# Hybrid block on 8 cores: recurrence gates issued amid the key products, its root amid the compression, half of the values' projection and one output product amid the attention units

## The chip, the cores and the metric

One Trainium2 chip; the kernel runs on all 8 of its cores at once. The metric is the device time of one execution in microseconds, that of the slowest core. Each core computes 64 of the 512 rows of the output and reads nothing from the others. A core has five engines that run side by side and wait for one another through semaphores: TensorE (PE) multiplies, VectorE (DVE) and ScalarE (ACT) work element by element, GpSimd (POOL) fills masks, SyncE (SP) issues the transfers.

## The reference

One layer for x of 512 by 1024 in float32, cut to what matters here:

```python
mod = silu(c) @ w_ada + b_ada; shift, scale, gate = split(mod, 3)
h = rms_norm(x, norm_g) * (1 + scale) + shift
proj = h @ w_in                      # x_lru, z_lru, q, k/v of three branches, gate_logits, z_nsa
# recurrence
xc = causal_depthwise_conv(x_lru, 4 taps)
r, i = sigmoid(xc @ w_a + b_a), sigmoid(xc @ w_x + b_x)      # 8 blocks of 64
log_a = -8 * r * softplus(-lam); a = exp(log_a)
u = sqrt(-expm1(2 * log_a)) * (i * xc)
h_lru = scan(h = a * h_prev + u)
y_lru = rms_norm(h_lru, g_out_lru) * silu(z_lru)
# attention: keys and queries get rms_norm; compressed keys and values go through gelu(flat @ w1) @ w2
o_nsa = g0 * compressed + g1 * selected + g2 * window        # 8 heads, 2 key heads
y_nsa = rms_norm(o_nsa, g_out_nsa) * silu(z_nsa)
out = x + gate * (concat(y_lru, y_nsa) @ w_out)
```

With 512 positions all blocks are selected, so the selected and the window branch are both causal softmax attention over all keys.

## The kernel before, in words

Every engine has its program written out by hand, in the order in which it runs; nothing is scheduled by a planner. An instruction behind a wait on its engine waits too.

**Stage 1** (`phase_a`) builds h in a high and a low part (two float32r numbers for one float32) for all 512 rows, channel group by channel group, and multiplies it by the weights of the recurrence's input and of the compression's input. VectorE sets its pace.

**Stage 2** is TensorE's: `own_project` for the queries (two halves of 16 products), `kv_high` and `kv_low` for keys and values. A call `kv_high(t, half, s)` is 8 products for one group of 128 rows, `kv_low` is 4; `half` is the half of the 1024 channels, s = 0 are the keys, s = 1 the values. Between them stand `gates_of(ct)`, 4 groups of products of the recurrence's two gates, whose results ScalarE takes from one pair of PSUM banks (`rg_act(ct)`: one tanh of 128x512 and two of 64x512), so that group ct + 1 waits for ct's tanh. ScalarE then makes the decay (`decay(ct)`: an exponential, a tanh and a square), VectorE the input gate. `hidden` is the compression's first layer, 64 products. `keys_turned` and `queries_turned` transpose the normalised keys and queries; their reciprocal roots are computed by VectorE in 11 small steps (`rsqrt`), with no table of ScalarE.

**Stage 3** is the attention: 8 units u (head pair and branch). For each, `scores(u)` (TensorE), `add_bias(u)` (VectorE: adds the bias, takes the row's minimum), `prob(u)` (ScalarE: exponential), `factor(u)` (VectorE: reciprocal of the sum, scaling), `turn(u)` (TensorE: four transposes), `pt_copy(u)` (ScalarE), `values(u)` (TensorE). Buffers are two or three deep. Between the units stand `z_project` (4 halves), the compression's second layer and its own small attention (`compressed_keys`, `compressed_low`, `compressed_scores`, ...), the output gate's sum (`gate_acc`, 8 operations of 128x1024 on VectorE), and the rest of the recurrence: `lru_factor`, one square root of 128x2048 on ScalarE, `lru_input`, four scans. The square root's table is another one than that of exp and tanh, so ScalarE loads a table before it and one after it.

**The tail**: `out_project(0)` multiplies the recurrence's half by w_out, `out_project(CT)` the attention's half; both halves are scaled, added to x and stored.

SyncE issues the weights in the order of `ITEMS`, each into a slot of `ITEM_SLOTS`, and waits for what the slot held before (`slot_wait`); all else on that queue stands behind such a wait.

## Time and profile before

| | us |
|---|---|
| time, median of 3 runs (lowest, highest) | 156.4 (156.38, 158.02) |
| time of the profiled execution | 157.2 |
| its span, slowest core (core 3) | 155.4 |
| spans of the 8 cores | 151.2 to 155.4 |
| PE busy, of 155.4 | 135.8 (87%) |
| weight loads busy | 100.0 (64%) |
| DVE busy | 119.4 (77%) |
| ACT busy | 74.8 (48%) |

The span runs from a core's first instruction to its last; the profiled execution took 1.8 us more than the span of its slowest core. The profile is that of core 3 where no other core is named. PE's busy time is modelled at its ends, since products overlap. "Granted clock" is the share of TensorE's full clock of 2.4 GHz: 1.0, or 0.5 for 1.2 GHz.

### The profile page before, as it was taken

The numbers are of one execution on the slowest core, as the hardware profiler recorded it, in microseconds if no ns is written. First come the engines' busy times: TensorE is split into PE (matmuls) and PEld (weight loads), VectorE is DVE, ScalarE is ACT, GpSimd is POOL, SyncE is SP. The second block draws the span as 40 slices with busy tenths as digits, with TensorE's granted clock in tenths as the row PEclk, the third lists the DMA queues.
The fourth block names the chain that finished last, engine by engine and source line by source line (L and its number), as shares of the span: only waits on it lengthen the run. The fifth ranks groups of instructions, "written<-read, shape, count | busy, mean of one in ns | idle before, by whom it ended". The sixth has DMA issues, their size and how long they took to land.

```text
span 155.4 us, 2428 instructions; the slowest of 8 cores (151.2 to 155.4 us)
## 1 busy us (share of the span) xinstructions
PE 135.8 (87%) x918; PEld 100.0 (64%) x918; DVE 119.4 (77%) x260; ACT 74.8 (48%) x125; POOL 6.6 (4%) x19
## 2 busy tenths in 40 slices
PE   2749639999999889999999999999894989999970
PEld 1149627788777667899776856866463666885410
DVE  1386979999999994999992489978967999961231
ACT  3493241234431265860156799798495344435200
POOL 4000000000000012700000000000000000000000
PEclk9999999999999999999999999999999955558999
DMA  4999999999999959999997000199999994100002
GB/s 99 208 286 337 336 333 328 287 345 336 304 325 348 340 202 289 299 294 332 321 363 327 2 4 0 42 297 289 306 331 314 333 380 167 46 4 0 0 0 70
DMA packets 6223, 35.83 MB, mean 231 GB/s; under 512 B 706, under 2 KB 962, under 8 KB 2884
## 3 DMA queue, kind: packets, MB, share of 16 engines
q1 hardware_dynamic: 6130, 35.55, 71.7%
q8 instruction: 7, 0.11, 0.3%
q10 hardware_dynamic: 82, 0.14, 0.2%
q14 instruction: 4, 0.03, 0.1%
HBM read 35.42 MB, written 0.26 MB: 230 GB/s over the span
## 4 chain that ended last, share of the span: by engine, by line
PE 45%; DVE 33%; DMA 7%; ACT 6%; issue 6%; SPq 1%; DVEq 0%
DVE raw L659 12%; DMA xc<-x_t 7%; DVE a_lo L676 5%; PE ps L1008 5%; PE ps L1018 5%; PE ps L1212 5%; PE ps L1079 5%; PE ps L1009 4%; DVE h_hl L681 3%; PE ps L979 3%; PE ps L1187 3%; PE ps L1176 3%; PE ps L1056 3%; PE ps L996 2%; PE ps L1196 2%
## 5 line engine op out<-in xcount | busy, mean ns | idle before, releaser
L979 PE MATMUL ps<-h_hl,a_hi 128*128 128x512 f32 x96 | 32.1, 417 | 3.8 <-DVE h_hl L681 3.8
L979 PEld LDWEIGHTS ps<-h_hl,a_hi 128*128 128x128 f32 x96 | 19.0, 202 | 9.5 <-issue 3.1
L659 DVE CUSTOM_DVE_ANT_0 raw<-raw,c_b,xc 128x1024 f32<-128x1024 f32 x16 | 19.9, 1279 | 0.0
L979 PE MATMUL ps<-h_hl,a_lo 128*128 128x512 f32 x48 | 19.7, 410 | 0.0
L405 ACT ACTIVATE h_hl<-xc,mod 128x512 fp32r<-128x512 f32 x8 | 5.8, 725 | 23.8 <-DVE xc L669 23.8
L1008 PE MATMUL ps<-hi,h_hl 128*128 128x256 f32 x64 | 16.0, 289 | 0.1
L1009 PE MATMUL ps<-hi,h_hl 128*128 128x256 f32 x64 | 15.6, 282 | 0.0
L1008 PEld LDWEIGHTS ps<-hi,h_hl 128*128 128x128 f32 x64 | 12.2, 191 | 2.2 <-issue 2.2
L1009 PEld LDWEIGHTS ps<-hi,h_hl 128*128 128x128 f32 x64 | 12.3, 191 | 0.0
L503 ACT ACTIVATE sc_sb<-sc_sb,negmax 128x512 f32<-128x512 f32 x8 | 5.8, 720 | 12.2 <-DVE negmax L883 12.2
L996 PE MATMUL ps<-raw,h_own 128*64 128x256 f32 x96 | 11.6, 384 | 0.0
L979 PEld LDWEIGHTS ps<-h_hl,a_lo 128*128 128x128 f32 x48 | 9.6, 200 | 2.3
L1196 PEld LDWEIGHTS ps<-pt,v_sb 128*64 128x64 f32 x128 | 6.0, 179 | 6.9 <-ACT pt L509 5.1
L748 DVE SCALAR_TENSOR_TENSOR gacc<-raw,c_silu,gacc 128x1024 f32<-128x1024 f32 x8 | 10.2, 1276 | 0.1
L963 PEld LDWEIGHTS ps<-ones,sq_sum 128*128 128x128 f32 x32 | 7.0, 329 | 4.8 <-DVE sq_sum L598 4.8
L963 PE MATMUL ps<-ones,sq_sum 128*128 128x1 f32 x32 | 7.2, 354 | 3.1 <-DVE sq_sum L598 3.1
L1196 PE MATMUL ps<-pt,v_sb 128*64 128x64 f32 x128 | 7.2, 274 | 2.9 <-ACT pt L509 2.9
L1018 PEld LDWEIGHTS ps<-raw_lo,h_hl 128*128 128x128 f32 x64 | 8.2, 192 | 1.6 <-issue 1.6
L1018 PE MATMUL ps<-raw_lo,h_hl 128*128 128x256 f32 x64 | 9.0, 286 | 0.0
L1176 PE MATMUL ps<-k_st,q_st 64*128 64x512 f32 x24 | 8.8, 484 | 0.1
L996 PEld LDWEIGHTS ps<-raw,h_own 128*64 128x64 f32 x96 | 6.4, 137 | 3.3 <-issue 0.7
L716 DVE SCALAR_TENSOR_TENSOR lru_h<-lru_x,xc,lru_h 128x512 f32<-128x512 f32 x12 | 8.1, 746 | 0.1
(201 smaller groups left out, 243.2 us busy)
## 6 DMA issues: line engine op xcount, KB each, us to landing
raw<-w_p SPq DMA_DIRECT2D x12, 1024.0 KB, 15.6
raw<-ada SPq DMA_DIRECT2D x8, 1024.0 KB, 15.5
w<-w SPq DMA_DIRECT2D x2, 2048.0 KB, 14.9
raw<-gate_w SPq DMA_DIRECT2D x4, 1024.0 KB, 14.0
a_raw<-w_a SPq DMA_DIRECT2D x8, 384.0 KB, 16.1
xc<-x_t SPq DMA_DIRECT2D x3, 512.0 KB, 8.7
xc<-x_t SPq DMA_DIRECT2D x1, 568.0 KB, 5.4
bd<-w_rg SPq DMA_DIRECT2D x1, 256.0 KB, 10.1
```

Source lines behind the costliest of these rows:

```text
L659: v.tensor_tensor_reduce(out=r[:, part], in0=r[:, part], in1=c_b[:], scale=0.5, scalar=b_col[:, part, k:k + 1], op0=ALU.mult, op1=ALU.add, ...
L676: v.tensor_tensor(a_lo[k % A_HL][:], a_raw[k % A_RAW][:], a_hi[k % A_HL][:].bitcast(F32), ALU.subtract).then_inc(a_lo_ready, 1)
L716: v.scalar_tensor_tensor(out=lru_h[:, ct, :], in0=lru_x[:, ct, i:i + S], scalar=cols_a[:, ct, R_CW + i:R_CW + i + 1], in1=lru_h[:, ct, :], ...
L748: ins = v.scalar_tensor_tensor(out=gacc[:], in0=r[:, j, :], scalar=c_silu[:, k:k + 1], in1=gacc[:], op0=ALU.mult, op1=ALU.add)
L963: last = mm(bank(B_SS)[:, 64 + t:65 + t], sq_sum[:, n, t * P:(t + 1) * P], ones[:, 0:1], start=(n == 0 and t == 0), stop=(n == 3 and t == ...
L979: last = mm(dst, w[k % A_HL][:, cols], a[:, k, :], start=(k == 0 and n == 0), stop=(k == KC - 1 and n == 2))
L996: last = mm(ps[e * OWN:e * OWN + OWN, dst[0], dst[1]:dst[1] + 256], h_own[:, k, :], w_own(p0 + half)[:, kk, e * 256:e * 256 + 256], start= ...
L1008: mm(dst, h_lo[:, k, tok], w_hi(p)[:, kk, cols], start=(k == 0 and t % 2 == 0), stop=False)
L1009: mm(dst, h_hi[:, k, tok], w_hi(p)[:, kk, cols], start=False, stop=False)
L1018: last = mm(dst, h_hi[:, k, t * P:(t + 1) * P], w_lo(p)[:, kk, s * 256:(s + 1) * 256], start=False, stop=(k == KC - 1 and t % 2 == 1))
L1176: last = mm(bank(B_S[u % 2]), q_st[rows, qp, a % 2, :], k_st[rows, b, kp, :], start=(n == 0), stop=(n == 2))
L1196: last = mm(ps[e * HD:e * HD + HD, B_O, a * OWN:(a + 1) * OWN], v_sb[:, b, a // 2, kt, :], pt[u % 2][:, kt, e * HD:e * HD + HD], start=(u ...
```

## The change

The order of the work changes on all engines but GpSimd; two computations change their form.

- Recurrence: group 0 of the gates' products now stands amid the high products of keys and values of the first half, the other groups follow there; `conv(0)` and `conv(2)` run back to back. The square in `decay` is gone: with d = a, the kernel used (1 + d^2) times a tanh under the root, and now uses (1 + d) times the root of a tanh of half the argument. So ScalarE takes the root of the tanh (`lru_root`, two of 128x2x512) before VectorE multiplies, and both roots stand ahead of the attention units, between the squares of the keys.
- The reciprocal roots of keys and queries are taken by ScalarE's square root in the same table's stay and one reciprocal of VectorE.
- `hidden` is cut in two halves of 32 products, with the transposes between them.
- The values' second half (4 calls of `value_keys`, each 8 high and 4 low products) moves behind the first scores; `out_project(0)` moves from the tail to before `turn(7)`.
- Transfers: the second half of the queries' weights goes into a slot that is free early, ahead of the second half of keys and values; `bd`, the gates' weights, follows that; gate weights and z weights change places.

Cut to its core:

```diff
-ITEMS = [("ada", k) for k in range(KC)] + [("w", 0), ("w", 1), ("w", 3), ("w", 2), ("w1", 0), ("w1", 1), ("gate", 0), ("gate", 1),
-                                           ("w", 4), ("w", 5), ("gate", 2), ("w", 6), ("w", 7), ("gate", 3), ("w", 8), ("w", 9), ("w", 10), ("w", 11)]
+ITEMS = [("ada", k) for k in range(KC)] + [("w", 0), ("w", 1), ("w", 2), ("w", 3), ("w1", 0), ("w1", 1), ("gate", 0), ("w", 4),
+                                           ("w", 5), ("gate", 1), ("w", 6), ("w", 7), ("gate", 2), ("gate", 3), ("w", 8), ("w", 9), ("w", 10), ("w", 11)]
...
-ITEM_SLOTS = [(k % 4,) for k in range(KC)] + [(0,), (10,), (1,), (5,), (2, 3), (11, 12), (10,), (0,),
-                                              (8,), (2,), (3,), (11,), (12,), (10,), (0,), (1,), (9,), (6,)]
+ITEM_SLOTS = [(k % 4,) for k in range(KC)] + [(0,), (10,), (15,), (1,), (2, 3), (11, 12), (10,), (0,),
+                                              (8,), (10,), (2,), (3,), (11,), (12,), (10,), (1,), (9,), (6,)]
...
@@ -273,7 +273,7 @@
         elif slot in (4, 5):
             eng.wait_ge(a_lo_ready, KC)
         elif slot == 15:
-            eng.wait_ge(one_less_a2, 2)
+            eng.wait_ge(x_sqsum, 4)
...
+            if (kind, p) == ("w", PKV[1]):
+                sp.dma_start(bd[:], bd_dram).then_inc(bd_in, 16)
...
-        hi(PKV[1])
...
+        hi(PKV[1])
...
@@ -473,29 +471,40 @@
 
             act.wait_ge(ix_ready, ct + 1)
             sc.activation(lru_d[:, ct, :], lru_c[:, ct, :], ACT.Exp, scale=n4sp[:, ct:ct + 1], bias=n4sp[:, ct:ct + 1]).then_inc(a_ready, 1)
-            sc.activation(lru_x[:, ct, 0:S], lru_c[:, ct, :], ACT.Tanh, scale=p4sp[:, ct:ct + 1], bias=p4sp[:, ct:ct + 1]).then_inc(a_ready, 1)
-            act.wait_ge(a_ready, 3 * ct + 2)
-            sc.activation(lru_c[:, ct, :], lru_d[:, ct, :], ACT.Square).then_inc(a_ready, 1)
+            sc.activation(lru_x[:, ct, 0:S], lru_c[:, ct, :], ACT.Tanh, scale=p2sp[:, ct:ct + 1], bias=p2sp[:, ct:ct + 1]).then_inc(a_ready, 1)
+
+        def lru_root(n):
+
+            act.wait_ge(a_ready, 4 * (n + 1))
+            two = slice(2 * n, 2 * n + 2)
+            sc.activation(lru_x[:, two, 0:S], lru_x[:, two, 0:S], ACT.Sqrt, scale=0.25).then_inc(sqrt_ready, 1)
 
         rg_act(0)
         rg_act(1)
+        decay(0)
+        rg_act(2)
+        decay(1)
+        rg_act(3)
+        act.wait_ge(g24_mm, 1)
+        sc.activation(gates[:], bank(B_G24)[:, 256:256 + NG // 2].rearrange("p (r h) -> p r h", r=NBR), ACT.Tanh, scale=0.5).then_inc(g24_tanh, 1)
+        decay(2)
         key_squares(0)
-        rg_act(2)
+        decay(3)
+        sc.activation(root[:, 2:3], eps[:], ACT.Sqrt).then_inc(rs_root, 1)
+        lru_root(0)
         key_squares(1)
-        decay(0)
-        rg_act(3)
-        decay(1)
-        decay(2)
-        gelu_square()
+        act.wait_ge(k_sum, 3)
+        sc.activation(rs[:], ss[:], ACT.Sqrt, scale=1.0 / HD, bias=eps[:, 0:1]).then_inc(rs_kq, 1)
+        lru_root(1)
+        sc.activation(root[:, 3:4], eps[:], ACT.Exp).then_inc(rs_root, 1)
         for b in range(2):
             act.wait_ge(kt_mm, b + 1)
             sc.activation(k_st[:, b, 0, :], bank(B_KT[b]), ACT.Identity, scale=gk[:, b:b + 1]).then_inc(k_hi, 1)
         act.wait_ge(qt_mm, 1)
...
@@ -513,40 +522,37 @@
             sc.activation(z_raw[n][:], bank(B_Z)[:, n * 256:n * 256 + 256], ACT.Copy).then_inc(z_out, 1)
 
         prob(0)
+        prob(1)
+        value_rows(0)
+        pt_copy(0)
         hidden_copy()
-        prob(1)
+        prob(2)
+        value_rows(1)
         act.wait_ge(kc_mm, 1)
         sc.activation(kc_m[:], bank(B_CK)[:, 256:256 + CW], ACT.Square, scale=0.5).then_inc(kc_sq, 1)
-        decay(3)
-        pt_copy(0)
+        pt_copy(1)
+        prob(3)
         z_copy(0)
-        prob(2)
-        pt_copy(1)
-        sc.activation(root[:, 2:3], eps[:], ACT.Sqrt).then_inc(rs_root, 1)
-        act.wait_ge(one_less_a2, 2)
-        sc.activation(lru_c[:], lru_c[:], ACT.Sqrt, scale=0.25).then_inc(sqrt_ready, 1)
-        sc.activation(root[:, 3:4], eps[:], ACT.Exp).then_inc(rs_root, 1)
+        pt_copy(2)
+        prob(4)
         act.wait_ge(kc_full, 1)
         sc.activation(kc_st[:, 0, :], kc_f[:], ACT.Copy).then_inc(kc_hi, 1)
-        prob(3)
...
+        v.tensor_reduce(ss[:, 4 * T:], q_sqs[:], AX.X, ALU.add).then_inc(k_sum, 1)
+        input_gate(3)
+        gate_acc(0)
         key_sum(0)
-        input_gate(2)
         key_sum(1)
-        dve.wait_ge(k_sum, 2)
-        link(v.tensor_scalar(ss[:], ss[:], 1.0 / HD, EPS, ALU.mult, ALU.add))
-        rsqrt(rs[:], ss[:], nt[:])
+        dve.wait_ge(rs_kq, 1)
+        link(v.reciprocal(rs[:], rs[:]))
...
-            dve.wait_ge(a_ready, 6 * (n + 1))
+            dve.wait_ge(sqrt_ready, n + 1)
             two = slice(2 * n, 2 * n + 2)
-            v.scalar_tensor_tensor(out=lru_c[:, two], in0=lru_c[:, two], scalar=1.0, in1=lru_x[:, two, 0:S], op0=ALU.add,
-                                   op1=ALU.mult).then_inc(one_less_a2, 1)
-
-        gate_acc(0)
-        gate_acc(1, (0,))
+            v.scalar_tensor_tensor(out=lru_c[:, two], in0=lru_d[:, two], scalar=1.0, in1=lru_x[:, two, 0:S], op0=ALU.add,
+                                   op1=ALU.mult).then_inc(lru_fac, 1)
+
+        lru_factor(0)
...
+        gelu_mult()
         factor(0)
         factor(1)
+        lru_input()
+        add_bias(2)
+        gate_acc(1, (0,))
+        factor(2)
         gate_acc(1, (1,))
+        add_bias(3)
...
-        add_bias(2)
-        lru_factor(1)
-        factor(2)
+        factor(3)
+        lru_scan(0, 1)
+        add_bias(4)
...
+        own_project((B_Q, 0), PQ)
...
+        pe.wait_ge(hi_done, 1)
+        pe.wait_ge(lru_x_ready, 2)
+        for t in range(T):
+            kv_high(t, 0, 0)
+        pe.wait_ge(lru_x_ready, CT)
+        kv_high(0, 0, 1)
         gates_of(0)
+        kv_high(1, 0, 1)
+        kv_high(2, 0, 1)
+        gates_of(1)
+        kv_high(3, 0, 1)
+        for t in range(3):
+            kv_low(t, 0, 0)
+        gates_of(2)
+        kv_low(3, 0, 0)
+        for t in range(T):
+            kv_low(t, 0, 1)
+        gates_of(3)
+        branch_gates()
         pe.wait_ge(hi_done, 2)
...
-        hidden()
+        hidden(range(8))
+        keys_turned()
         queries_turned()
-        keys_turned()
-        for t in range(2, T):
+        hidden(range(8, 16))
+
+        def value_keys(t):
...
@@ -1221,44 +1236,50 @@
 
         scores(0)
         scores(1)
+        value_keys(0)
+        value_keys(1)
+        scores(2)
+        turn(0)
         hidden_turned()
+        value_keys(2)
+        value_keys(3)
+        compressed_keys()
         z_project(0, (0,))
-        compressed_keys()
-        turn(0)
         compressed_squares()
+        turn(1)
+        values(0)
+        scores(3)
         z_project(0, (1,))
-        scores(2)
-        values(0)
-        turn(1)
-        scores(3)
+        turn(2)
         values(1)
-        turn(2)
+        scores(4)
         z_project(1, (0,))
-        scores(4)
+        turn(3)
         values(2)
-        z_project(1, (1,))
-        turn(3)
         compressed_scores()
         scores(5)
+        z_project(1, (1,))
+        turn(4)
         values(3)
-        turn(4)
         scores(6)
-        values(4)
-        turn(5)
-        scores(7)
-        values(5)
-        compressed_values()
-        turn(6)
         z_turn(1)
         z_turn(0)
-        values(6)
+        turn(5)
+        values(4)
+        compressed_values()
+        scores(7)
         pe.wait_ge(l_sq, 1)
         pe.wait_ge(cs_sub, 1)
         token_squares(320, B_LSS, l_ss)
+        turn(6)
+        values(5)
+        pe.wait_ge(biased, UNITS)
+        pe.wait_ge(yl_ready, 1)
+        out_project(0, B_OUTL)
...
-        pe.wait_ge(yl_ready, 1)
-        out_project(0, B_OUTL)
```


**ScalarE, where the recurrence's gates begin, before.** `g24_mm` is the branch gates' product, `rg_mm` the recurrence gates' products.

```order
L415 ACTIVATE lru_h<-lru_x,xc 128x512 x3
L449 ACT_TABLE_LOAD
L449 ACTIVATE gates<-ps 128x12 [waits g24_mm]
L451 ACTIVATE q_sqs<-ps 128x256 [waits piece_done]
L455 ACTIVATE lru_c<-ps,hb 128x512 [waits rg_mm,lam_step,cols_ready]
```

**The same place in the changed kernel.**

```order
L414 ACTIVATE lru_h<-lru_x,xc 128x512 x3
L369 ACTIVATE hi_104<-raw_64 128x2048 [waits raw_in1]
L449 ACTIVATE q_sqs<-ps 128x256 [waits piece_done]
L453 ACT_TABLE_LOAD [waits rg_mm,lam_step]
L453 ACTIVATE lru_c<-ps,hb 128x512 [waits cols_ready]
```

The table load stood before the wait for a product; now it stands behind the wait for the first gate's product.

**TensorE, the first units, before.** L1176 is scores, L1117 the hidden layer turned, L996 half of a z projection, L1187 a unit's probabilities turned, L1196 a unit's values, L1132 and L1138 the compressed keys.

```order
L1176 MATMUL ps<-k_st,q_st 128x512 x6
L1117 MATMUL ps<-ident,gl_h 128x128 x2
L996 MATMUL ps<-raw_71,h_own 64x256 x8
L1132 MATMUL ps<-gl_g,w_sb 64x32 x4
L1187 MATMUL ps<-ident,sc_sb_123 128x128 x4
L1138 MATMUL ps<-kc_m,blocks 128x32
L996 MATMUL ps<-raw_65,h_own 64x256 x8
L1176 MATMUL ps<-k_st,q_st 128x512 x3
```

**The same units in the changed kernel**, from the third scores on; L1189 is scores, L1200 turned, L1130 the hidden layer turned, L1018, L1019 and L1028 the values' products, L1145 and L1151 the compressed keys, L1006 a z projection, L1211 values.

```order
L1189 MATMUL ps<-k_st,q_st 128x512 x3
L1200 MATMUL ps<-ident,sc_sb_123 128x128 x4
L1130 MATMUL ps<-ident,gl_h 128x128 x2
L1018 MATMUL ps<-hi_104,h_hl 128x256
L1019 MATMUL ps<-hi_104,h_hl 128x256
...
L1028 MATMUL ps<-raw_lo_80,h_hl 128x256 x4
L1145 MATMUL ps<-gl_g,w_sb 64x32 x4
L1006 MATMUL ps<-raw_63,h_own 64x256 x8
L1151 MATMUL ps<-kc_m,blocks 128x32
L1200 MATMUL ps<-ident,sc_sb_124 128x128 x4
L1211 MATMUL ps<-pt_141,v_sb 64x64 x8
L1189 MATMUL ps<-k_st,q_st 128x512 x3
```

Four calls of `value_keys` (two of them before these rows) now stand between the first scores and the first values.

## Rows read from the trace of the kernel before

**Rows 1.** The page: granted TensorE clock in 40 slices of the span, in tenths.

```profile
PEclk9999999999999999999999999999999955558999
```

**Rows 2.** Spans and mean granted clock: core 0, and the slowest core 3.

```profile
core 0: 152.3 us, clock 0.988
...
core 3: 155.4 us, clock 0.944
```

**Rows 3.** Stretches of core 3: bounds and length, busy time by engine, PE clock, DMA.

```profile
115.00:120.00 5.00, 2.90 (x33) 1.72 (x31) 2.37 (x6) 3.77 (x7) 0.00 (x0) 1.00 1.00 315
```

**Rows 4.** Timeline, ACT of core 3: start, length, engine, line, operation; the root.

```profile
112.68 1.28 ACT L525 ACT_TABLE_LOAD   x1
...
114.08 1.90 ACT L527 ACTIVATE lru_c<-lru_c 128x2048 f32<-128x2048 f32 x1
116.00 1.28 ACT L528 ACT_TABLE_LOAD   x1
```

**Rows 5.** Timeline, TensorE of core 3: the product after that wait.

```profile
118.85 0.69 PE L1196 MATMUL ps<-pt,v_sb 128*64 128x64 f32 x16 [2.10 <-ACT pt L509]
```

**Rows 6.** Timeline, TensorE of core 0: one step at half clock, two at full.

```profile
119.46 2.86 PE L996 MATMUL ps<-raw,h_own 128*64 128x256 f32 x16
...
125.91 0.66 PE L1187 MATMUL ps<-ident,sc_sb 128*128 128x128 f32 x4
126.50 0.96 PE L1176 MATMUL ps<-k_st,q_st 64*128 64x512 f32 x3
```

**Rows 7.** Timeline, TensorE of core 3: three steps at half clock.

```profile
129.43 1.12 PE L1187 MATMUL ps<-ident,sc_sb 128*128 128x128 f32 x4
130.47 1.65 PE L1176 MATMUL ps<-k_st,q_st 64*128 64x512 f32 x3
132.05 1.12 PE L1196 MATMUL ps<-pt,v_sb 128*64 128x64 f32 x16
```

**Rows 8.** Timeline, TensorE of core 3: from the projections to the first scores.

```profile
60.80 1.95 PE L996 MATMUL ps<-raw,h_own 128*64 128x256 f32 x16
...
77.36 0.64 PE L1056 MATMUL ps<-lru_h,bd 64*64 64x512 f32 x1
...
90.82 7.13 PE L1079 MATMUL ps<-w,cmp_x 128*62 128x256 f32 x64
...
102.16 1.66 PE L1176 MATMUL ps<-k_st,q_st 64*128 64x512 f32 x6
```

**Rows 9.** Chain of waits, core 3: start, length, what; 32 small products in a row.

```profile
70.78 3.84 PE ps L1018 x32
```

**Rows 10.** Timeline, ScalarE of core 3: one gate, one exponential.

```profile
78.58 0.69 ACT L455 ACTIVATE lru_c<-ps,hb 128x512 f32<-128x512 f32 x1 [0.72 <-PE ps L1057]
79.30 1.39 ACT L459 ACTIVATE lru_d<-ps,hb 64x512 f32<-64x512 f32 x2
...
93.15 0.81 ACT L475 ACTIVATE lru_d<-lru_c,n4sp 128x512 f32<-128x512 f32 x1
```

**Rows 11.** Timeline, VectorE of core 3: reciprocal roots of keys and queries, and their use.

```profile
89.88 0.18 DVE L576 TENSOR_SCALAR nt<-ss 128x20 int32<-128x20 int32 x1
...
92.22 1.29 DVE L785 TENSOR_TENSOR kn<-ps,rs 128x512 f32<-128x512 f32 x2
```

**Rows 12.** Timeline, VectorE of core 3: compressed keys, first and last; a factor; two scans.

```profile
107.57 0.18 DVE L839 TENSOR_SCALAR kc_r<-ps 128x32 f32<-128x32 f32 x1
...
110.47 0.25 DVE L842 SCALAR_TENSOR_TENSOR kc_f<-ps,gk,kc_r 128x32 f32<-128x32 f32 x1
...
120.46 0.55 DVE L890 TENSOR_SCALAR sc_sb<-sc_sb,fac,gates 128x512 f32<-128x512 f32 x1
...
122.73 2.33 DVE L835 TENSOR_TENSOR_SCAN lru_h<-lru_d,lru_c 128x512 f32<-128x512 f32 x2
```

**Rows 13.** Timeline, TensorE of core 3: the two output products.

```profile
143.02 3.65 PE L1212 MATMUL ps<-raw,y 128*64 128x512 f32 x16
...
146.94 3.63 PE L1212 MATMUL ps<-raw,y 128*64 128x512 f32 x16
```

211 lines of the change are left out of this document (92 added, 119 removed).

## The prediction

> **What bounds the kernel now.** I read the page's clock line first: TensorE runs at full clock up to some 124 us and then at half of it for about 17 us of the last stretch [rows 1]. The cores differ in just that: core 0, at a mean clock of 0.988, ends at 152.3 us, core 3, at 0.944, at 155.4 [rows 2]. So 3.1 us of the slowest core are the price of the longer stretch at 1.2 GHz. Ahead of it, between 115 and 120 us, TensorE was busy for only 2.90 of 5 us [rows 3]. ScalarE's timeline says why: a table load, the square root of 1.90 us and a second table load stand in one row between two units [rows 4], and the next values' products wait 2.10 us for a copy that stands behind them [rows 5].
>
> From 60.8 to 102.2 us TensorE works almost without a pause: that is stage 2, and its length is the sum of its products [rows 8]. From the first scores (102.2) to the second output product (which starts at 146.9 and is followed by products only [rows 13]) the three engines hand work to one another, and the waits are many and short.
>
> **The change, part by part**, against core 3's span of 155.4 us. Durations are at full clock unless I say otherwise.
>
> 1. *The root leaves the units.* Two loads (2 x 1.28) and 1.90 us of ScalarE go, and the wait of 2.10 with them [rows 4, 5]. They come back in stage 2, as two loads and twice 0.95.
>
> 2. *The first gate.* TensorE now does both query projections (2 x 1.9 from 60.8), five high groups of 8 products (0.12 each by the 32 that took 3.84: 0.96 a group) and gate group 0 (about 1.0), then two more high groups: it is ready for group 1 at 60.8 + 3.8 + 4.8 + 1.0 + 1.9 = 72.4 [rows 8, 9]. ScalarE's first tanh came 1.2 us after the first gate product (77.36 to 78.58), and a group's three take 0.69 + 1.39 = 2.1 us [rows 8, 10]. Products at 69.5, tanh possible at 70.7; but the table load now stands behind that very wait and adds 1.28: tanh from 72.0 to 74.1. Group 1 waits for it, on TensorE's queue ahead of everything: **+1.8**. Without the load in that place it would be 0.4.
>  How dear is a load? The rows have 1.28, and the next work starts at once (the root ends at 115.98, the load starts at 116.00) [rows 4]. The Trainium skill (ScalarE: Activation LUTs, What ACT_TABLE_LOAD costs) puts a drain of about 1.38 us beside each load of about 1.28. No such gap stands in the rows, so I take 1.28; by the page this place and the next would cost 2.8 us more in all.
>
> 3. *The keys' chain.* From group 1's products (74.1 to 75.3) ScalarE has this without a gap: three more groups of gates (3 x 2.1), four decays at two passes each (4 x 1.5, the exponential being 0.81 [rows 10]), the branch gates 0.2, two squares of keys 1.2, a load 1.3, one root 1.0, two small ones 0.2. That is 16.2: 91.6. VectorE's sum (0.7), ScalarE's small root 0.3, a reciprocal 0.2 and the keys' scaling 1.3 lead to 94.1. The old 11 steps took 2.3 (89.88 to 92.22) [rows 11]; they go from VectorE, but the path is now ScalarE's. TensorE meanwhile, from 74.2: three gate groups 3.1, one high and eight low groups 4.8, branch gates 1.0, keys of half 1 (48 products) 5.8, half of the hidden layer (7.1/2 [rows 8]) 3.5 = 92.4. So the transposes wait: **+1.7**. Work behind it (32 products, 3.5 us) then covers ScalarE's second load and VectorE's low parts.
>
> 4. *Values moved.* 4 x 12 products x 0.12 = 5.8 us leave the path to the first scores and come back between them. Sum for the first scores: 102.2 - 5.8 + 1.8 + 1.7 = 99.9.
>
> 5. *The units.* TensorE's work there, each step by the distance to the next: 8 turns at 0.59, 8 scores at about 0.88, 8 values at about 0.61 (16.6; turns to scores is 125.91 to 126.50 [rows 6]), 4 half projections at 1.9, two output products at 3.55 (start to end 3.65 [rows 13]) and the small ones, some 6.8 (estimated from their timeline): 38.1 us. On core 3 the stretch took 150.7 - 102.2 = 48.5, so 10.4 were waits and slow clock. In the changed kernel it is 38.1 + 5.8 = 43.9, and these waits by my count:
>  - The compressed keys' chain. VectorE starts it after `add_bias(3)`: 0.7, then 14 steps from 107.57 to 110.7 = 3.1, factor 0.75, two scans 2.33, `add_bias(4)` 0.7 [rows 12]; ScalarE's `prob(4)` 0.8 stands ahead of the small copy 0.2, then the low part 0.3: 8.9. TensorE has, from the same scores, two half projections, two turns, two values, one score: 7.1. Wait **1.9**, where the page had none.
>  - `turn(6)` waits for a factor behind the z gain: **0.9**.
>  - The tail. Before, `out_project(0)` (143.02 to 146.6) stood between the attention's sum and the second one and hid VectorE's product, ScalarE's square and the sum of squares [rows 13]. Moved ahead, it hides nothing: **1.0** of bare wait after the sum.
>  - Hops: 0.2.
>  Sum 4.0; 99.9 + 43.9 + 4.0 = 147.8 against 150.7: **-2.9** at full clock all the way.
>
> 6. *The clock.* TensorE has 5.8 us more of dense products in the units, but after `values(2)` comes the wait of 1.9, much as the 2.10 came before the fall of the clock on core 3 [rows 3, 5]. I expect one short fall, of the kind that core 0 had. On core 0 a half projection took 2.86 instead of 1.95 and values 1.12 instead of 0.69 [rows 5 to 7]: 0.9 + 0.4 = **+1.3**. Bounds: 0 if the clock holds (rival B), 4.9 for a long fall (rival A).
>
> 7. *Hidden.* Transfers: the order changes, not the bytes; the first wait for one, keys' half 1, has its cover in the moved conversion (by my count ScalarE does it from 65.8, and its product is wanted at 83). The later arrival of z and output weights is covered by the same queue: they were waited for by none. If that cover is gone, a 1 MB transfer costs some 3 us each. The four squares less (4 x 0.63) free ScalarE, which nobody waits for in the units. The gate sums (8 x 1.28) move later on VectorE and reach the product of `gacc` with 0.3 to spare.
>
> Sum: -2.9 + 1.3 = -1.6. The profiled execution took 157.2, 0.8 more than the median of 156.4; I hold the 1.8 around the span and take the difference from the median: **154.8 us**.
>
> **Rivals.** I call 1% (1.6 us) what a measurement of this kernel can tell from no change.
>
> - *A, slower: the long fall.* The slowest of 8 cores counts, and one long fall is enough. It cost core 3 only 3.1 us, as its TensorE had waits to give. In the changed order it has next to none. Units at 1.2 GHz: turn 1.04 for 0.59, scores 1.58 for 0.88 (130.47 to 132.05), values about 1.05 for 0.61 [rows 6, 7]. Three turns, three values, two scores, half of an output product and the small ones between come to 1.4 + 1.3 + 1.4 + 1.8 + 0.9 = 6.8, less the waits of 1.9 that they fill: 4.9. Time 156.4 - 2.9 + 4.9 = **158.4**. It decides from some 10 us at half clock (break-even at 2.9). For it: the same low work as before [rows 3]. Against: a dense z projection behind the expected fall, as on core 0 [rows 6], and the output product now before `turn(7)`. Chance 0.18.
> - *B, the clock holds.* No wait in the units over 2 us, 5.8 us of products more: 156.4 - 2.9 = **153.5**. With the waits of part 5 at half of my count, 151.6. Chance 0.20.
> - *C, stage 2 costs more.* If what follows a load starts later than the 1.28 in each of the two places, or VectorE's longer queue (compression's stack, bias, two gate sums ahead of `key_sum`) makes the keys later by another 2 us, the first scores come at 101.9 to 102.7: **157.1**, no change. Chance 0.15. The Trainium skill's drain of part 2 would act in this way and make it 157.6; the rows so far speak against it.
> - *D, nothing decides:* the waits only change places and the slowest core's clock stays as it was: 156.4. Chance 0.05.
>
> **Numbers.** My forecast has 0.42; its own range is 153.6 to 156.2. Faster by over 1% is below 154.8: B 0.20, half of the forecast 0.22, in all 0.42, and 0.03 from C's luck, 0.45. Slower by over 1% is above 158.0: A 0.17, C 0.05, in all 0.22. The rest, 0.33, is within 1%. The range goes from 152.6, half way to B's lower end, to 158.8, just past A, and leaves out some 2 in 10: B with fewer waits, and A with C.
>
> **What will show it.** ScalarE: a table load directly before the first gate tanh, and TensorE idle about 1.8 us before gate group 1; idle about 1.7 us before the first key transpose, released by VectorE's scaling. First scores near 99.9. In the units no table load, a wait of 1 to 2.5 us before the 12 products of 32 columns, and no wait over 2.5 us elsewhere. The clock line: one slice near 0.5 where now stand three. Bare wait of about 1 us before the last output product. I am wrong if the first scores stay above 101, if the wait before the compressed scores is over 3 us, or if the slowest core keeps over 10 us at half clock.

## The result and the profile after

The changed kernel takes 158.2 us (median of 20 runs, 156.65 to 160.34), the kernel before on the same chip 156.88 (20 runs). The ratio is 1.010, with a 95% interval of 1.007 to 1.013: **slower by 1%**, where I had forecast 1% faster. A second comparison on another chip gave 1.0102 [1.0052, 1.0151]. Here and below a time is the median of all executions, while a ratio leaves out those in which one die (four of the cores) ran over 1% longer than the other at a lower clock, and those over 1.5% above the fastest of the same kernel. The profiled execution of the changed kernel took 157.93 us, 1.7 more than its span of 156.2.

The page of the changed kernel (slowest core 2), the line that answers to [rows 1]:

```profile
PEclk9999999999999999999999999999999759999779
```

In place of one long fall there are two shorter ones: 6.8 us from 122.7 on, and 3.4 us from 146.6 on. The spans and mean clocks of its cores, against [rows 2]:

```profile
core 0: 153.7 us, clock 0.978
...
core 2: 156.2 us, clock 0.967
core 3: 153.5 us, clock 0.978
...
core 5: 156.1 us, clock 0.949
core 6: 156.1 us, clock 0.967
```

The slowest core is at 0.967, a better clock than the 0.944 of [rows 2], and yet it is slower. That is the riddle of this case.

Both slowest cores begin the query projection at about the same time (60.7 and 60.8), so instants can be compared. Timeline of ScalarE, core 2 (start, length, engine, line, operation, in brackets the idle time and its releaser), against [rows 10]:

```profile
70.47 1.28 ACT L453 ACT_TABLE_LOAD   x1 [2.77 <-PE ps L1060]
71.77 0.69 ACT L453 ACTIVATE lru_c<-ps,hb 128x512 f32<-128x512 f32 x1
```

TensorE of the same core, from the second gate group to the last product; it answers to [rows 8] and [rows 13]:

```profile
74.01 0.61 PE L1059 MATMUL ps<-lru_h,bd 64*64 64x512 f32 x1 [1.55 <-ACT lru_d L457]
...
94.17 1.09 PE L1070 MATMUL ps<-ident,kn 128*128 128x128 f32 x8 [1.26 <-DVE kn L797]
...
99.01 1.66 PE L1189 MATMUL ps<-k_st,q_st 64*128 64x512 f32 x6
...
121.28 1.95 PE L1169 MATMUL ps<-kc_st,q_st 64*128 64x32 f32 x12 [1.50 <-DVE kc_st L857]
123.07 1.62 PE L1189 MATMUL ps<-k_st,q_st 64*128 64x512 f32 x3
124.63 3.68 PE L1006 MATMUL ps<-raw,h_own 128*64 128x256 f32 x16
...
145.60 0.63 PE L1234 MATMUL ps<-ones,y_sq 128*64 128x1 f32 x16 [1.50 <-ACT y_sq L564]
146.09 5.33 PE L1227 MATMUL ps<-raw,y 128*64 128x512 f32 x16
```

First scores come at 99.01 (102.16 before). From there it goes worse than forecast. L1169 is the compressed scores, L1006 a half projection, L1234 the squares of the attention sum, L1227 an output product. The half projection of 124.63 takes 3.68 in place of 1.95, the last output product 5.33 in place of 3.63. Both lie in stretches at 1.2 GHz. The first fall came behind a wait of 1.50 and a row of small products; the second behind the bare wait of 1.50 after the attention sum.

**How the riddle resolves.** I cut every profiled execution at two marks that each core has: the start of the query projection, and the first scores. The first distance is the same on all cores of a kernel: 41.2 us before (41.4 on one core), 38.3 after. The second, from the first scores to the end of the last product, varies with the clock. Views of stretches over that distance (bounds, right within 0.1 us, and length, busy time of TensorE, weight loads, VectorE, ScalarE and GpSimd, granted clock, transfers). The kernel before, run again, cores 6, 3 and 2:

```profile
99.99:145.75 45.76, 39.53 (x368) 24.48 (x368) 33.58 (x80) 23.93 (x54) 0.00 (x0) 0.96 0.58 189
...
101.59:147.41 45.82, 41.88 (x368) 26.48 (x368) 33.47 (x80) 24.21 (x54) 0.00 (x0) 0.89 0.61 200
...
100.79:147.55 46.76, 43.76 (x368) 27.52 (x368) 33.77 (x80) 24.32 (x54) 0.00 (x0) 0.85 0.57 186
```

The kernel before in its first profile, core 3, the slowest:

```profile
102.16:150.57 48.41, 45.03 (x368) 28.76 (x368) 33.66 (x80) 24.37 (x55) 0.00 (x0) 0.82 0.59 189
```

The changed kernel, run again, cores 3, 7 and 2:

```profile
97.63:146.78 49.15, 45.47 (x418) 29.89 (x416) 34.60 (x82) 18.54 (x45) 0.00 (x0) 0.97 0.55 177
...
99.03:149.90 50.87, 47.26 (x418) 30.45 (x416) 34.47 (x82) 18.54 (x45) 0.00 (x0) 0.93 0.54 171
...
99.13:151.54 52.41, 48.76 (x418) 31.20 (x416) 34.60 (x82) 18.52 (x45) 0.00 (x0) 0.90 0.52 166
```

Before, 4.2 us more of TensorE's busy time (39.53 to 43.76) lengthen the stretch by 1.0: its idle time shrinks from 6.2 to 3.0 us. After, 3.3 us more lengthen it by 3.3: its idle time stays at 3.6 to 3.7 on these three cores (3.4 to 3.6 on the others). Call *lost* the length times what is missing of the granted clock: 6.8 us at half clock lose 3.4. The changed kernel lost 4.1 us per core in its two profiled executions, the kernel before 5.0.

So it loses less, and pays nearly all of it. Against 47.6, the length of its stretch on a core that lost nothing (from experiment 6, where added products fill one wait and move nothing else), it pays 0.91 to 0.96 us for each us lost at half clock, and 0.78 and 0.86 on the two cores that also ran at 0.81 of the clock. No core of the kernel before was without a loss. Its cores that lost 1.7 us took 45.7; from there, 3.4 us more lost cost 0.1 to 0.2, 5.1 more cost 1.1, and 6.8 more (core 3) cost 2.7: about 0.05, 0.2 and 0.4 for each.

### The profile page after: what moved, and what is told of

It reads as the page before. It is cut to its first block, busy times and chain, and to the rows that moved or that the text cites. A ratio compares the mean times of both kernels' runs of the same rounds, so it can differ in the third digit from the quotient of the medians.

```text
span 156.2 us, 2412 instructions; the slowest of 8 cores (153.5 to 156.2 us)
## 1 busy us (share of the span) xinstructions
PE 133.6 (86%) x918; PEld 96.4 (62%) x918; DVE 117.6 (75%) x249; ACT 72.6 (47%) x123; POOL 4.8 (3%) x19
## 4 chain that ended last, share of the span: by engine, by line
PE 45%; DVE 31%; ACT 8%; DMA 7%; issue 6%; SPq 1%; DVEq 0%; ACTq 0%
DVE raw L665 12%; DMA xc<-x_t 7%; PE ps L1006 6%; PE ps L1227 6%; DVE a_lo L682 5%; PE ps L1028 4%; PE ps L1018 4%; PE ps L1189 4%; PE ps L1019 4%; DVE h_hl L687 3%; PE ps L989 3%; PE ps L1059 3%; PE ps L1081 2%; PE ps L1200 2%; PE ps L1211 2%
## 5 line engine op out<-in xcount | busy, mean ns | idle before, releaser
L989 PEld LDWEIGHTS ps<-h_hl,a_hi 128*128 128x128 f32 x96 | 18.6, 199 | 10.2 <-DVE a_lo L682 3.4
L1018 PE MATMUL ps<-hi,h_hl 128*128 128x256 f32 x64 | 16.4, 292 | 0.0
L1019 PE MATMUL ps<-hi,h_hl 128*128 128x256 f32 x64 | 15.8, 282 | 0.0
L1018 PEld LDWEIGHTS ps<-hi,h_hl 128*128 128x128 f32 x64 | 12.2, 191 | 2.4 <-issue 2.4
L1006 PE MATMUL ps<-raw,h_own 128*64 128x256 f32 x96 | 13.2, 426 | 0.0
L1019 PEld LDWEIGHTS ps<-hi,h_hl 128*128 128x128 f32 x64 | 12.2, 191 | 0.0
L1006 PEld LDWEIGHTS ps<-raw,h_own 128*64 128x64 f32 x96 | 7.2, 151 | 5.1 <-issue 2.9
L895 DVE CUSTOM_DVE_ANT_0 sc_sb<-ps,bias 128x512 f32<-128x512 f32 x8 | 5.4, 684 | 6.5 <-PE ps L1189 6.5
L746 DVE SCALAR_TENSOR_TENSOR gacc<-raw,c_silu,gacc 128x1024 f32<-128x1024 f32 x8 | 10.2, 1280 | 0.1
L1028 PE MATMUL ps<-raw_lo,h_hl 128*128 128x256 f32 x64 | 9.4, 284 | 0.0
L1227 PE MATMUL ps<-raw,y 128*64 128x512 f32 x32 | 8.9, 711 | 0.0
L1028 PEld LDWEIGHTS ps<-raw_lo,h_hl 128*128 128x128 f32 x64 | 8.4, 192 | 0.8 <-issue 0.8
L518 ACT ACTIVATE pt<-ps 128x512 f32<-128x512 f32 x8 | 4.7, 591 | 7.3 <-PE ps L1200 7.3
L1189 PE MATMUL ps<-k_st,q_st 64*128 64x512 f32 x24 | 8.1, 452 | 0.0
```

The costliest lines, as they stand in the source:

```text
L746: ins = v.scalar_tensor_tensor(out=gacc[:], in0=r[:, j, :], scalar=c_silu[:, k:k + 1], in1=gacc[:], op0=ALU.mult, op1=ALU.add)
L989: last = mm(dst, w[k % A_HL][:, cols], a[:, k, :], start=(k == 0 and n == 0), stop=(k == KC - 1 and n == 2))
L1006: last = mm(ps[e * OWN:e * OWN + OWN, dst[0], dst[1]:dst[1] + 256], h_own[:, k, :], w_own(p0 + half)[:, kk, e * 256:e * 256 + 256], start= ...
L1018: mm(dst, h_lo[:, k, tok], w_hi(p)[:, kk, cols], start=(k == 0 and t % 2 == 0), stop=False)
L1019: mm(dst, h_hi[:, k, tok], w_hi(p)[:, kk, cols], start=False, stop=False)
L1028: last = mm(dst, h_hi[:, k, t * P:(t + 1) * P], w_lo(p)[:, kk, s * 256:(s + 1) * 256], start=False, stop=(k == KC - 1 and t % 2 == 1))
```

## The experiments

All ratios are to the kernel before in the same comparison. A is the distance from the query projection to the first scores; B, from the first scores to the end of the last product, stands by the time lost: nothing, about 1.7 us, about 3.4. A dash: no core of the profiled executions lost that much. The kernel before took 45.8 to 45.9 where it lost 5.1, 46.8 at 6.8 and 48.4 at 8.5; the changed kernel 52.4 at 5.1.

| kernel | time, us | ratio [95%] | A | B, lost 0 | B, 1.7 | B, 3.4 |
|---|---|---|---|---|---|---|
| before_again | 155.8 | 0.999 [0.996, 1.002] | 41.2 | - | 45.7 | - |
| after_again | 158.08 | 1.010 [1.005, 1.015] | 38.3 | - | 49.15 | 50.9 |
| outback | 157.8 | 1.013 [1.010, 1.017] | 38.3 | 48.95 | 50.5 | 52.1 |
| swap | 156.62 | 1.0055 [1.003, 1.008] | 38.3 | - | 48.4 | 50.0 |
| split | 155.97 | 0.998 [0.994, 1.0025] | 38.3 | 46.6 | 48.2 | 49.8 |
| tailfill_2 | 158.14 | 1.0085 [1.004, 1.013] | 38.3 | - | 50.2 | 51.8 |
| tailfill3 | 157.13 | 1.010 [1.004, 1.016] | 38.3 | 47.7 | 49.3 | 50.8 |
| tailfill3_2 | 157.73 | 1.005 [1.000, 1.010] | 38.3 | - | 49.4 | 50.8 |
| midfill | 158.15 | 1.010 [1.004, 1.016] | 38.3 | 47.6 | 49.2 | 50.8 |
| split_kc_2 | 153.75 | 0.984 [0.980, 0.9885] | 38.3 | 46.1 | 46.6 to 47.6 | 49.1 |
| split_warm_2 | 155.15 | 0.993 [0.988, 0.998] | 37.0 | - | 48.2 | 49.7 |
| split_keysq | 154.64 | 0.995 [0.991, 1.000] | 37.5 | 46.6 | 48.2 | 49.8 |
| split_all_2 | 151.49 | 0.969 [0.965, 0.9735] | 36.1 | 46.1 | 46.6 to 47.5 | 48.3 to 49.1 |
| best | 149.22 | 0.961 [0.9565, 0.965] | 36.1 | 45.1 | 46.0 | - |

My theory 1: the order of the changed kernel is as short as forecast at full clock, but it has no slack for a fall of the clock, and its bare tail invites one more. The rivals: the order itself is longer (theory 2), or VectorE is the limit (theory 3).

**1. The kernel before, again.**

> The kernel before, once more, for its cores. Theory 1 (the new order is shorter at full clock, but lies bare to a fall of TensorE's clock): the spans of this kernel's cores hang little on their granted clock, some 3 us between cores at 0.94 and at 0.99 as in its first profile (152.3 and 152.7 at 0.988, 153.6 to 155.4 at 0.943), and none comes below 151.5. Theory 2 (the new order is longer at any clock, the falls cost both kernels alike): its cores at 0.98 and more come out near 150, as those of the changed kernel do (149.7 to 151.7 at 0.99).

The view of stretches above shows the small dependence on the clock. But three cores (150.4, 150.7 and 151.3) are under the bound of 151.5 that I had named; that part missed, and theory 2 has some truth: where both have lost 1.7 us, the order after is the longer one, 38.3 + 49.15 = 87.5 against 86.9. Whether it is shorter where neither loses anything no run shows, as the kernel before lost 1.7 us or more on all 16 cores. What theory 1 rests on came out: 10.2 us at half clock on core 3 cost 0.1 us more than 3.4 us on core 6.

**2. The recurrence's output product back behind the attention sum.**

```
-        pe.wait_ge(biased, UNITS)
-        pe.wait_ge(yl_ready, 1)
-        out_project(0, B_OUTL)
         turn(7)
...
+        pe.wait_ge(biased, UNITS)
+        pe.wait_ge(yl_ready, 1)
+        out_project(0, B_OUTL)
         pe.wait_ge(o_sq, 1)
```

> The changed kernel with the output product of the recurrence's half put back behind the attention sum. Theory 1 (in the changed kernel thin work and a bare wait after the attention sum let the clock fall late, and the last output product takes 5.2 us in place of 3.6): no half-clock stretch after 140 us, the last 32 columns-of-512 product takes 3.6 again, but the order itself costs at full clock: TensorE idles over 1 us ahead of turn 7, the attention sum ends 0.5 to 1 earlier, and 3.6 of product lie behind it in place of 1.5 of wait; cores at 0.99 come out at 150.5 to 151.5, the time is within 0.5 of the changed kernel's 158.2. Theory 2 (the order of the tail is at fault, not the clock): the time falls by over 1 us, to 157 or less, also on cores of the same granted clock.

No half-clock stretch touches the last product on any of 8 cores (it did on 5 of 8 in both executions of the changed kernel), and it takes 3.63 everywhere. But B without loss is 48.95 against 47.6. TensorE of core 6 shows why: the first wait stands in the changed kernel too (0.56), the waits of 1.19 and 1.39 the product had covered.

```profile
131.41 0.66 PE L1200 MATMUL ps<-ident,sc_sb 128*128 128x128 f32 x4 [0.55 <-DVE sc_sb L902]
...
133.87 0.66 PE L1200 MATMUL ps<-ident,sc_sb 128*128 128x128 f32 x4 [1.19 <-DVE sc_sb L902]
...
137.77 1.08 PE L1281 MATMUL ps<-gacc,ones 128*64 128x512 f32 x4 [1.39 <-DVE gacc L746]
```

Theory 1's two halves hold and nearly cancel: 1.013 beside 1.010, the time 0.4 under 158.2. The cost in order is larger than it had said: the core without a loss spans 152.1, where it had 150.5 to 151.5 for cores at 0.99. So the move of this product alone is shown neither as the loss nor as a gain.

**3. Scores 5 ahead of the compressed scores.**

```
-        compressed_scores()
         scores(5)
+        compressed_scores()
```

> The changed kernel with scores 5 ahead of the compressed scores on TensorE. Theory 1 (TensorE's 1.50 us of wait for the compressed keys at 119.8 us costs its length, and the half-clock fall that begins at 120.6 to 124.6 on all eight cores comes after it and costs 1.7 to 3.4 more): the wait goes, scores 5 fill it, the fall comes later or is shorter, granted clock 0.98 or more on most cores, time 155 to 157. Theory 2 (the fall comes at its time whatever TensorE does there): the wait goes and the fall stays, 157 to 158. Theory 3 (VectorE sets this stretch through its scans, the wait is only slack): the wait turns up again ahead of turn 4 or turn 5, no change.

TensorE of core 0:

```profile
120.72 1.98 PE L1169 MATMUL ps<-kc_st,q_st 64*128 64x32 f32 x12 [0.61 <-DVE kc_st L857]
```

The wait shrank from 1.50 to 0.61 and B by 0.75 to 0.9. It did not come back further on, so theory 3 (VectorE as the limit) is out for this wait. The time, 156.62, is in theory 1's range, but its clock is not: the first fall stayed on all eight cores, 3.4 us on six and 6.8 on two (6.8 on four of eight in both executions of the changed kernel), and one core was at 0.98 or more where it had most.

**4. The last output product begun before the squares.**

```
+        pe.wait_ge(yn_ready, 1)
+        out_project(CT, B_OUTN, (0, 1))
         pe.wait_ge(o_sq, 1)
         pe.wait_ge(z_ready, 2)
         token_squares(64, B_OSS, o_ss)
-        pe.wait_ge(yn_ready, 1)
-        out_project(CT, B_OUTN)
+        out_project(CT, B_OUTN, (2, 3))
```

> The changed kernel with the last output product begun as soon as y is ready, its token squares set between its first and second half. Theory 1 (the tail's path is attention sum, y, square on ScalarE, squares on TensorE, product, and ScalarE's table load ahead of the square is on it): 0.95 to 1.4 us less at the same clock, and the late half-clock stretch, which then meets the same work, stays; time 157.0 to 157.4. Rival (the root behind the squares ends last when it starts later): no change or up to 0.5 more. Rival (the shorter wait keeps the clock up): 155.5 to 156.5.

155.97: the second rival's range. TensorE of core 4, which had lost 3.4 us further up:

```profile
144.47 1.94 PE L1227 MATMUL ps<-raw,y 128*64 128x512 f32 x8 [0.55 <-DVE y L942]
146.24 0.58 PE L1235 MATMUL ps<-ones,y_sq 128*64 128x1 f32 x16
146.68 1.92 PE L1227 MATMUL ps<-raw,y 128*64 128x512 f32 x8
```

The wait is 0.55 in place of 1.50, B without loss is 1.0 shorter (46.6), as theory 1 had it. Against theory 1, which let the late half-clock stretch stay, no core has one in the product.

**5. Filling the bare wait.** Theory 1 says that the late fall costs by itself. To take away the fall and leave the order, I repeated some of the recurrence's output products into a free bank in that wait; nothing reads them.

```
+        for n in range(6):          # tailfill3: range(3)
+            half = n % 2
+            mm(ps[half * OWN:..., B_PT[1], :], y[:, n // 2, :],
+               w_own(PO + half)[:, n // 2, :], start=True, stop=True)
         pe.wait_ge(o_sq, 1)
```

> The changed kernel with six products of 512 columns (64 wide, 0.22 us each) repeated into a free bank while TensorE waits 1.5 us for ScalarE's square of the attention sum; their results are not read. Theory 1 (the bare wait behind thin products lets the clock fall late, and the fall costs 1.7 us on the last output product): the order and the instant at which the last product may start are unchanged, yet no half-clock stretch begins after 142 us, and the time is 1 to 2 us under the changed kernel's: 156.3 to 157.2. Theory 2 (what the split version gained over the changed kernel, 2.2 us, came from starting the product 1.0 to 1.5 us earlier alone): the late falls stay or their absence is worth nothing, 158 to 158.5.

In this comparison the cores of every kernel, that before too, mostly stood at 0.81 of the clock from some 31 us on, so its times (167.69, ratio 1.003) say nothing on falls at full clock.

> The kernel of tailfill once more, since every run of that comparison, those of the kernel before too, fell on cores held at 0.81 of the clock for nearly the whole span. Theory 1 (the bare wait lets the clock fall late): no fall after 142 us in the changed kernel with six filling products, 156.3 to 157.2 where the kernel before has 156.3. Theory 2: late falls stay or cost nothing, 158 to 158.5.

Each filling product took 0.45 us and not the 0.22 that I wrote, so six of them outlasted the wait and put the last product off by 1.0 us. No fall to half clock came in it, but 158.14 (1.0085) is theory 2's range. The delay of 1.0 hides what the missing fall may have given, so this run does not decide.

> The changed kernel with three filling products of 512 columns (0.45 us each, 1.35 in all) in the wait of 1.5 us behind the attention sum. The last output product starts at the same instant as in the changed kernel. Theory 1 (late falls cost by themselves): none begins after 142 us, the last product takes 3.6 on all cores, 1.0 to 1.5 us less than the changed kernel, 0.999 to 1.004 of the kernel before. Theory 2 (only the start of the product counts): 1.008 to 1.012 of the kernel before, as the changed kernel (1.010) and the first filler (1.0085).

Core 5, late in the order:

```profile
143.89 1.93 PE L1298 MATMUL ps<-raw,y 128*64 128x512 f32 x6
...
146.09 3.63 PE L1227 MATMUL ps<-raw,y 128*64 128x512 f32 x15
```

The product starts at the instant of the changed kernel (146.09) and takes 3.63 in place of 5.33. Yet the ratio was theory 2's, 1.010. The two had run on different chips, so they ran side by side:

> The changed kernel once more, on the chip that tailfill3_2 runs on. Both theories: 1.007 to 1.013 of the kernel before; late falls on four cores or more of the profiled execution; spans that grow by 1.2 to 1.5 us for each 0.01 of granted clock, where those of the kernel before grow by 0.5.

> The kernel of tailfill3, side by side with the changed kernel. Theory 1 (the late fall is worth its 1.7 us on the core that has it, and the slowest core often has it): 0.5 to 1.5 us under after_again. Theory 2 (the slowest core is set by the first, longer fall, and the late one falls on others): within 0.4 of after_again.

The pattern of after_again came as expected: the late fall on 5 of 8 cores and, over the executions that the ratio counts, 1.3 us of span for 0.01 of mean clock, beside 0.4 for the kernel before. The mean clock counts the time after TensorE's last product too, where a fall costs nothing; B by the time lost is the better measure. tailfill3_2 stood at 1.005 against 1.010, some 0.8 us less, in theory 1's range. But the intervals overlap, and the medians of all executions lie only 0.35 us apart (157.73 and 158.08), which is theory 2's range. Taken together, the late fall came only where the wait is bare: half clock in the last product on 20 of 32 cores there, on none of 80 where the wait is covered, filled or shortened (profiled executions of the kernels in the table and of the first of the changed kernel). What the fall costs on the core that has it is plain, 1.7 us. On the slowest of eight it came to between 0 and 0.8 us; that it is worth anything there is not shown.

**6. Filling the wait for the compressed keys.**

```
+        pe.wait_ge(biased, 4)
+        for n in range(6):
+            mm(bank(B_S[1]), q_st[0:HD, 0, 0, :], k_st[0:HD, 1, 0, :], start=True, stop=True)
         compressed_scores()
```

> The changed kernel with six products of 512 columns (scores 5's own operands, into the bank that scores 5 overwrites) in TensorE's wait for the compressed keys. Theory 1 (the first fall answers that wait): the instants of the order are unchanged at full clock, but the fall at 120.6 to 124.6 goes on most cores or is 3.4 us on all, 156 to 157. Theory 2 (the fall answers the thin products of turns, values and compressed scores, or the time since the start, and not this wait): six to eight cores still fall there, 157.5 to 158.5.

The wait is gone and the later instants are the same at full clock. 158.15 (1.010) is theory 2's range, and the first fall came on seven of eight cores, though 3.4 us long on all seven, which was theory 1's second case. The mean clock over all its runs, 0.970, is that of the changed kernel (0.971 and 0.968). So this wait alone does not bring the first fall; whether it makes it longer, and what brings it, stay open. Its core 3 had no loss at all and gives B at full clock: 47.6.

**7. The compressed keys earlier**, on the split version.

```
-        prob(4)
         act.wait_ge(kc_full, 1)
         sc.activation(kc_st[:, 0, :], kc_f[:], ACT.Copy).then_inc(kc_hi, 1)
+        prob(4)
...
         factor(3)
+        compressed_low()
         lru_scan(0, 1)
         add_bias(4)
-        compressed_low()
```

> The split version (155.97) with the compressed keys' copy ahead of prob 4 on ScalarE and their low part ahead of the scans on VectorE. Theory 1 (TensorE's wait of 1.50 for the compressed keys is on the path, and the fall that follows it costs more where it is long): the wait is gone, 1.0 to 1.5 us less, half-clock stretches of 3.4 us at most, 154.0 to 155.0. Rival (VectorE sets the stretch through the scans and scores 5 to 7's biases): the wait turns up ahead of turn 4 to 6, and the time stays within 0.5 of 155.97.

> The kernel of split_kc once more on a chip whose clock is not held down. In the first comparison it stood at 0.9855 of the kernel before. If its parts are worth the same at full clock: 0.98 to 0.985 of the kernel before, 153.5 to 154.2 where that has 156.5. If the gain was one of the held clock: 0.995, as the split version.

0.9855 where most cores stood at 0.81 of the clock, 0.984 where they did not: 153.75. The compressed scores come 1.6 us sooner, but without loss B falls only by 0.5, for a wait that was 0.55 has grown; core 0:

```profile
130.63 0.66 PE L1200 MATMUL ps<-ident,sc_sb 128*128 128x128 f32 x4 [1.59 <-DVE sc_sb L902]
```

Theory 1 and its rival each have part: two thirds of the wait moved on to turn 6. That wait takes up part of a fall that comes ahead of it: on the cores that fell at 121 to 123 us, idle time is 1.2 in place of 2.2 and B 46.6 to 46.7, 0.5 for 1.7 lost; on the core that fell at 131, behind the wait, B is 47.55. So one kernel shows a small and a large price. The rest of the gain goes with the time lost, 1.3 us per core in place of 2.4, in one profiled execution of each.

**8. The table load ahead of the gate**, on the split version.

```
+        sc.activation(warm[:], eps[:], ACT.Tanh).then_inc(rs_warm, 1)
         rg_act(0)
```

> The split version with one hyperbolic tangent of a single column on ScalarE ahead of the wait for the first gate's product, so that the table load of 1.28 us stands in ScalarE's idle time. If the prediction's second step holds (the load stands between the first gate's product and its first tangent and costs TensorE its length): TensorE's wait ahead of the second gate group (1.55) falls to 0.3, keys and first scores come 1.2 to 1.3 us earlier, and the time is 1.0 to 1.3 less, 154.7 to 155.0. Rival (TensorE waits further on for VectorE's gates or for ScalarE's chain of keys as long as before, so that the step was paid in slack): first scores within 0.4 of 99.0, no change.

> The kernel of split_warm on a chip whose clock is not held down. If step 2 cost its length: 1.0 to 1.3 us less than the split version (0.998 of the kernel before), so 0.990 to 0.992; key transposes at 92.9 in place of 94.1. If it was paid in slack: 0.996 to 1.0.

ScalarE, then TensorE, of core 2:

```profile
67.48 1.28 ACT L485 ACT_TABLE_LOAD   x1
68.77 0.20 ACT L485 ACTIVATE warm<-eps 128x1 f32<-128x1 f32 x1
70.17 0.69 ACT L456 ACTIVATE lru_c<-ps,hb 128x512 f32<-128x512 f32 x1 [1.19 <-PE ps L1064]
```

```profile
72.42 0.61 PE L1063 MATMUL ps<-lru_h,bd 64*64 64x512 f32 x1 [0.19 <-ACT lru_d L460]
...
92.57 1.09 PE L1074 MATMUL ps<-ident,kn 128*128 128x128 f32 x8 [1.26 <-DVE kn L801]
```

The wait fell from 1.55 to 0.19, and A by 1.36, on every core. The ratio, 0.993, lies between the two ranges that I had given: 0.5% under the split version's, less than the 0.9% that the step makes, and the intervals overlap.

**9. The keys' squares ahead of the root**, on the split version.

```
         decay(3)
+        key_squares(1)
         sc.activation(root[:, 2:3], eps[:], ACT.Sqrt).then_inc(rs_root, 1)
-        lru_root(0)
-        key_squares(1)
         act.wait_ge(k_sum, 3)
         sc.activation(rs[:], ss[:], ACT.Sqrt, ...).then_inc(rs_kq, 1)
+        lru_root(0)
```

> The split version with only the squares of the second half of the keys and the keys' root ahead of the table load and of the recurrence's roots. Theory (the keys' chain on ScalarE sets the transposes, step 3): the table load and the root of 0.95 leave the chain, TensorE's wait of 1.26 ahead of the key transposes is down to 0.3, and 0.6 to 1.0 us less, 0.992 to 0.995 of the kernel before. Rival (the second half's keys come from TensorE no sooner than 89.3, and the load of 1.28 then stands behind the squares instead of ahead): within 0.2 of the split version, 0.998.

Core 0: the transposes' wait is 0.44 in place of 1.26, A is 0.83 shorter. The ratio is 0.995, the end of the range expected; its interval takes in the split version's 0.998 too.

```profile
93.17 1.09 PE L1070 MATMUL ps<-ident,kn 128*128 128x128 f32 x8 [0.44 <-DVE kn L797]
```

**10. The parts together.**

> The split version with both edits above, and with the squares of the second half of the keys ahead of ScalarE's table load and first root, the root of the keys' sums ahead of both roots of the recurrence. If the parts add up and the squares give 0.5 to 0.9: 152.0 to 153.5. Theory 1 of the clock adds nothing or a little more; if VectorE becomes the limit in the units, 154 to 155.

> The kernel of split_all once more on a chip whose clock is not held down. In the first comparison it stood at 0.971 of the kernel before, and four of its cores at 0.99 spanned 147.4. If that holds at full clock: slowest cores near 150, 151.5 to 152.5 in all, 0.968 to 0.975 of the kernel before, and under both kernels of the case.

The parts add up: A is 2.2 shorter (1.36 + 0.83), B that of split_kc; 151.49. Last, VectorE's factor 6 ahead of the z gain, for the wait of 1.59 ahead of turn 6:

```
         add_bias(6)
+        factor(6)
         z_gain(1)
...
-        factor(6)
```

> All of split_all (151.5, 0.969), and factor 6 ahead of the z gain on VectorE. Theory (the one wait over 1 us left in the units, 1.6 ahead of turn 6, is released by the factor that stands behind three operations of 0.42 and the wait for ScalarE's tangents): the wait falls to 0.3 to 0.6, 0.8 to 1.2 us less, 150.3 to 150.8, 0.961 to 0.965 of the kernel before. Rival (the output product of the recurrence's half then waits for y as long): no change, 0.969.

B without loss falls by 1.0 more, to 45.1, and half of the cores have no fall ahead of the end of the last product. 149.22 us: 3.9% under the kernel before, where the changed kernel is 1% over it. Its clock line:

```profile
PEclk9999999999999999999999999999999968999998
```

## Why the prediction was wrong

*Step 1, the root leaves the units*: right. ScalarE loads no table between the first scores and the tail.

*Step 2, the first gate*: right in place, a little large: 1.8 forecast, wait of 1.55 measured, and 1.36 given back when the load moved. The Trainium skill (ScalarE: Activation LUTs, What ACT_TABLE_LOAD costs) puts a drain of about 1.38 us beside the load. By it the load would hold up the tangent by some 2.7 us, an estimate. The trace disagrees: ScalarE had been idle for 2.77 us before the load, the tangent starts 1.30 after the load does, and 1.36 came back. The next load starts at 88.49, and the work before it ends at 88.48.

*Step 3, the keys' chain*: the transposes at 94.17 (forecast 94.1) with a wait of 1.26 (1.7), since TensorE was ready only at 92.9 (92.4). Two thirds of it was mere order: 0.83 came back when the squares went ahead of the root.

*Step 4, first scores*: 99.01, forecast 99.9; most of the difference is the two waits, 2.8 in place of 3.5.

*Step 5, the units at full clock*: 43.9 of work and 4.0 of waits forecast, 47.9; measured 47.6, of which 3.6 idle: compressed keys 1.50 (1.9), turn 6 0.56 (0.9), the tail 1.50 (1.0). The tail's is larger because ScalarE's square stood behind a copy and a table load: product y ready at 144.6, the square at 145.17. End of TensorE without loss: 60.7 + 38.3 + 47.6 = 146.6, forecast 147.8. As a term of the sum it measured 146.6 against 150.6, -4.0 in place of -2.9. But most of that is not the order's gain: core 3's end has 8.5 us lost in it, which cost 2.7 over the 45.7 of a core that lost 1.7. Against such a core the units are 1.9 longer and the front 2.9 shorter: -1.0. That comparison would have shown how little there was to lose to a fall.

*Step 6, the clock*, is the step that failed: the term was +1.3, it measured +4.8 on the slowest core (52.4 - 47.6), +4.1 in the mean of the first profiled execution. With it the sum comes out: -4.0 + 4.8 = +0.8 between the slowest cores' ends, as their spans of 155.4 and 156.2 have it. Three things were missed. The first fall was 6.8 us long on the slowest core, not the short one of core 0. A second fall, 3.4 us, came in the last product. And I took the price of a fall, 1.3, from three steps of the kernel before, where one of 3.4 us costs the changed kernel 1.55 to 1.7: the TensorE of the kernel before gave 3 us of idle time to its falls, the changed one gives next to none. Rival A had the mechanism, a TensorE without waits to give, and a price of 4.9 and 158.4. That the price fits so well is partly luck: it had one long fall, 6.8 us of lengthening and 1.9 us of waits that gave way; two shorter falls came, and the waits gave nothing. Its chance of 0.18 looks too small: the break-even it named was 2.9 us of lengthening, and two falls of 3.4 us pass it where each us lost costs 0.95.

The Trainium skill (TensorE: Matmul & The Clock Gate, HAM oscillation) reckons the price of slow time as its length times one half. The changed kernel nearly agrees, with 0.91 to 0.96 of it; the kernel before does not, with 0.05 to 0.4 of what it lost beyond the first 1.7 us, as its idle time took up the rest.

*Step 7, the hidden parts*: nothing against it; no transfer was waited for in the units.

*The signs that I named*: the load, the waits, first scores and the bare wait before the last product came as said. "One slice near 0.5" did not: there were two places. Of the three signs of error one appeared, and barely: the slowest core had 10.2 us at half clock, 6.8 and 3.4, where I had set the bound at 10.

## What to carry to other kernels

Slack on the engine whose clock can fall is insurance. An order that packs TensorE more densely can lose its gain to a fall of the clock; price each fall at the new order's idle time, not the old one's, and remember that the slowest of eight cores pays for the worst draw. Compare like with like: cores cut at marks of the program and sorted by time lost, rather than one slowest core against another.

When work is moved ahead out of a tail, look at what it covered. Here the three waits that the change left bare (1.55, 1.50, 1.50) and two more (1.26, and the one ahead of turn 6) could each be shortened by moving a few instructions or adding one, and the five small edits together were worth 4.9%, where the large change had cost 1%.

## What the hardware showed that was not expected

- A wait of 1.5 us behind small products was followed by a drop of TensorE to 1.2 GHz in the last product, on 20 of 32 cores. With three products repeated in that wait it did not come (16 cores).
- The first fall, between 119 and 125 us, came on nearly all cores of all versions with the same order, filled wait or not; with the compressed keys moved ahead it came there on three of eight cores (split_kc_2, split_all_2) and at 127 to 131 us on two and four more; the best version had it on four of eight. Its cause is open.
- There is a granted clock of 0.81 beside 1 and 0.5: on two cores of the changed kernel from 138.6 us on, and on nearly all cores of one chip from some 31 us to the end. The kernels kept their order there: 0.9855, 0.9775 and 0.971 of the kernel before for the compressed keys, the table load and all parts, the last near the 0.969 of the comparison where most cores were not at 0.81.
